# A hybrid encoder layer on eight cores: the first norm moved between the SSD output products, x2 rows kept in SBUF

**Profiler page.** The page is one execution under the profiler, slowest core; times in us unless marked ns, Lnnn a source line. Parts: engine busy times, 40 slices in busy tenths (PEclk is TensorE's granted clock), DMA queues, the critical chain, the costliest instruction groups (busy, mean ns, idle before and its releaser), DMA issues.

```text
span 3057.9 us, 58969 instructions; the slowest of 8 cores (3046.7 to 3057.9 us)
## 1 busy us (share of the span) xinstructions
PE 2754.4 (90%) x17500; PEld 1419.2 (46%) x17810; DVE 1778.6 (58%) x3836; ACT 1487.5 (49%) x4060; POOL 1157.7 (38%) x1570
## 2 busy tenths in 40 slices
PE   3967779999999999999999999999999999998977
PEld 2434434555445544455445544455445544454433
DVE  4645628674387537775387536775387636764231
ACT  2545516654266534665266534665266534664231
POOL 1036631354504562155503562154503562154501
PEclk9976689999999999999999999999999999999989
DMA  9987485796553355433553345433553354343534
GB/s 194 229 158 150 111 200 179 175 213 174 195 187 132 130 185 186 151 121 125 194 185 132 132 163 202 146 132 117 197 190 132 132 165 180 119 155 135 186 135 142
DMA packets 83285, 494.23 MB, mean 162 GB/s; under 512 B 10256, under 2 KB 10768, under 8 KB 34960
## 3 DMA queue, kind: packets, MB, share of 16 engines
q1 hardware_dynamic: 75312, 435.32, 41.7%
q0 software_dynamic: 7664, 55.12, 11.4%
HBM read 466.59 MB, written 79.45 MB: 179 GB/s over the span
## 4 chain that ended last, share of the span: by engine, by line
PE 60%; DVE 12%; DMA 11%; issue 10%; ACT 5%; POOL 1%; SPq 0%; DVEq 0%; ACTq 0%; POOLq 0%
PE psf L498 36%; PE psf L737 13%; DMA yp<-s_xb 2%; DMA wb_xbc<-s_wsl 2%; DMA s_wsl<-wb_gat 2%; DMA s_wsl<-w_xbc 2%; PE psf L790 1%; DVE s_HD L1468 1%; PE psf L788 1%; DMA s_wsl<-w_ada 1%; PE psf L649 1%; DVE s_VT L1264 1%; DMA s_wsl<-wb_so 1%; DVE s_xn L1248 1%; DVE s_bc L1479 1%
## 5 line engine op out<-in xcount | busy, mean ns | idle before, releaser
L498 PE MATMUL psf<-s_uT,s_wsl 128*128 128x512 bf16 x3493 | 798.8, 385 | 78.9 <-DVE s_bc L1481 28.1
L498 PEld LDWEIGHTS psf<-s_uT,s_wsl 128*128 128x128 bf16 x3584 | 349.2, 99 | 507.5 <-issue 117.4
L498 PE MATMUL psf<-s_VT,s_wsl 128*128 128x512 bf16 x1964 | 466.1, 380 | 7.2 <-DVE s_VT L1264 2.8
L737 PE MATMUL psf<-s_wsl,s_HD 128*128 128x512 bf16 x1977 | 468.4, 380 | 3.9 <-issue 0.9
L1185 ACT ACTIVATE s_E<-psf,s_da 128x128 f32<-128x128 f32 x1024 | 291.9, 368 | 228.4 <-PE psf L790 225.7
L1851 POOL TENSOR_TENSOR s_xg<-s_xs_all,s_wts 128x256 bf16<-128x256 bf16 x256 | 162.3, 634 | 611.5 <-DVE s_wts L1624 611.1
L1873 POOL TENSOR_TENSOR s_zs_all<-s_ybf,s_zs_all 128x256 bf16<-128x256 bf16 x256 | 176.8, 691 | 504.3 <-DVE s_ybf L1657 504.1
L1638 DVE TENSOR_TENSOR s_Mg<-s_E,psf 128x512 bf16<-128x512 f32 (+1 forms) x264 | 176.5, 668 | 253.0 <-ACT s_E L1185 251.2
L498 PEld LDWEIGHTS psf<-s_VT,s_wsl 128*128 128x128 bf16 x2048 | 194.3, 98 | 201.3 <-issue 7.5
L737 PEld LDWEIGHTS psf<-s_wsl,s_HD 128*128 128x128 bf16 x2048 | 196.1, 98 | 196.1 <-issue 2.4
L1017 ACT ACTIVATE s_HD<-psf,s_colp 128x512 f32<-128x512 f32 x256 | 195.5, 783 | 182.8 <-PE psf L498 137.3
(11 more groups left out here) (277 smaller groups left out, 4309.4 us busy)
## 6 DMA issues: line engine op xcount, KB each, us to landing
s_wsl<-wb_xbc SPq DMA_DIRECT2D x56, 1024.0 KB, 5.6
s_wsl<-wb_up SPq DMA_DIRECT2D x56, 1024.0 KB, 4.8
s_wsl<-wb_dn SPq DMA_DIRECT2D x56, 1024.0 KB, 4.9
s_xb<-xp SPq DMA_DIRECT2D x64, 512.0 KB, 4.5
s_wsl<-wb_z SPq DMA_DIRECT2D x28, 1024.0 KB, 5.5
s_wsl<-wb_gat SPq DMA_DIRECT2D x28, 1024.0 KB, 6.2
s_wsl<-wb_so SPq DMA_DIRECT2D x28, 1024.0 KB, 7.7
x_scr<-s_xb SPq DMA_DIRECT2D x32, 512.0 KB, 6.9
```

Source lines behind the costliest of these rows:

```text
L498: inst = e.matmul(out, lhsT=l, rhs=r, start=(i == 0), stop=(i == n - 1))
L737: inst = e.matmul(bank[j][0:nt, 0:512], lhsT=HD_[:, fc, o:o + nt], rhs=state["W"][:, kk, :], start=(fc == 0), stop=(fc == 31))
```

**Starting point.**

- time, 3 runs: median 3068.4 us, 3063.2 to 3471.37 us
- the profiled execution: 3058.95 us, span of its slowest core 3057.9 us
- cores of that execution: 3046.7 to 3057.9 us, mean granted clock 0.960 to 0.964
- TensorE (PE) busy: 2754.4 us, 90% of the span
- VectorE (DVE) busy: 1778.6 us, 58%
- ScalarE (ACT) busy: 1487.5 us, 49%
- GpSimd (POOL) busy: 1157.7 us, 38%
- moved by DMA: 494.23 MB, mean 162 GB/s

**Task.**

```python
def encoder_layer(x, ...):
    u = rms_norm(x, g_pre_mix) * (1 + sc1) + sh1            # the first norm
    proj = u @ w_in                                          # z, xBC, dt, pool input, gates
    ...
    xbc_c, conv_state = causal_dwconv(conv_hist, xbc, conv_w, conv_b)
    y, h_final = ssd_chunked(xs, dt, a, bm, cm, h0g)
    y_ssd = (yg * g_ssd_norm) @ w_ssd_out                    # "so"
    y_pool = einsum(pm, w_pool_group) * pool_scale           # "pl"
    gate_ssd, gate_pool = split(sigmoid(gates))              # "gat"
    mix = (gate_ssd * y_ssd + gate_pool * y_pool) @ w_o      # "wo"
    x = x + gt1 * rms_norm(mix, g_post_mix)                  # "x2"
    v = rms_norm(x, g_pre_mlp) * (1 + sc2) + sh2             # the second norm
    hdn = square(relu(v @ w_up))
    x = x + gt2 * rms_norm(hdn @ w_down, g_post_mlp)         # "fin"
```

**Modification.** The first norm of t1 is done in `gates_and_output` of the tile in front of it, between the eight pairs of "so" and "pl" products, and no longer in the scan before. The scale, the transposes and the eviction of one 128-row block each stand behind a numbered product. ScalarE takes the row statistics after the gate evictions. The "r" rows stay in their buffers from the first residual to the second, so that neither the store of x2 to DRAM nor its reload is left, and a step has two kinds of rows instead of three. The finished rows are stored in the next step, one after another, with weight loads between them, and only the later row load waits for the stores to be done. In tile 0 the two casts of the output projection's blocks are issued after products 1 and 3, not 3 and 5.

```diff
-    xseq = [("n", tiles[T], j) for T in range(min(2, NT)) for j in range(len(tiles[T].subs))]
+    xseq = [("n", tiles[0], j) for j in range(len(tiles[0].subs))]
     for t, t1, t2 in steps():
         if t is not None:
+            if t1 is not None:
+                xseq += [("n", t1, j) for j in range(len(t1.subs))]
             xseq += [("r", t, j) for j in range(len(t.subs))]
-            if t2 is not None:
-                xseq += [("n", t2, j) for j in range(len(t2.subs))]
-            xseq += [("f", t, j) for j in range(len(t.subs))]
...
+    N1T_AT = {1: 0, 2: 1, 4: 2, 5: 3}
+    N1_SCALE_AT = {0: 0, 1: 1, 2: 2, 3: 3}
+    N1_EVICT_AT = {2: 0, 3: 1, 5: 2, 6: 3}
...
     # TensorE, gates_and_output(t, t1), in the loop over dc
+                    if t1 is not None and dc in N1T_AT:
+                        norm_transposes(t1, N1T_AT[dc], "n1t", "xn1")
...
     # ScalarE, behind the gate evictions
+            for j in range(len(t1.subs)) if t1 is not None else ():
+                norm_stats(t1, j, 1)
...
     # VectorE, in the loop over dc
+                if t1 is not None:
+                    if dc in N1_EVICT_AT:
+                        norm1_evict(t1, N1_EVICT_AT[dc])
+                    if dc in N1_SCALE_AT:
+                        norm_scale(t1, N1_SCALE_AT[dc], "xn1")
...
     # GpSimd
-                if T == 0 and dc in (3, 5):
-                    cast_in(n_so + 4 + (dc - 3) // 2)
+                if T == 0 and dc in (1, 3):
+                    cast_in(n_so + 4 + dc // 2)
...
-            row = xb("f", t, j)
+            row = xb("r", t, j)
             pool.wait_ge(S["fm0"], at("fm0", T, j))
-            x_loaded(pool, "f", t, j)
+            pool.wait_ge(S["x2"], at("x2", T, j))
+            pool.wait_ge(S["xn2"], at("xn2", T, j))
...
     # the sync engine, gate and output stage
                 w_next(4)
-                x_upto("r", t, 0)
...
+                f_row = lambda j: store(xidx[("r", t.ti - 1, j)]) if t.ti else None
                 if t.ti:
                     w_next(1)
-                x_upto("r", t, 1)
+                f_row(0)
+                f_row(1)
                 sp.wait_ge(S["st"], at("st", t.ti, t.lk))
...
                 if t.ti:
                     w_next(1)
+                f_row(2)
+                f_row(3)
+                w_next(1)
+                x_upto("n", t1, 3)
+                w_next(3)
+                x_upto("r", t, 1)
+                if t.ti:
+                    w_next(1)
                 x_upto("r", t, 2)
-                w_next(2)
+                if t.ti:
+                    w_next(1)
                 x_upto("r", t, 3)
-                w_next(4)
+                if t.ti == 0:
+                    w_next(2)
...
     # the sync engine, scan: no rows between the weights any more
             if t is not None:
-                w_next(3)
-                x_upto("n", t2, 3)
-                w_next(5)
-                x_upto("f", t, 0)
-                w_next(2)
-                x_upto("f", t, 1)
-                w_next(2)
-                x_upto("f", t, 2)
-                w_next(2)
-                x_upto("f", t, t.lj)
-                w_next(2)
+                w_next(16)
```

More of the change, by code:

```diff
@@ L156, in build_once @@
     gs_scr = dscr("gs_scr", [2, 128, D], F32)
-    x2_scr = dscr("x2_scr", [NP_TOK, D], F32)
     ident_b = sb([128, 128], BF16, "ident_b")
@@ L311, in y_rows @@
         return yp_d[r:r + t.subs[j], :]
-    def x2_rows(t, j):
-        return x2_scr[t.row0 + t.offs[j]:t.row0 + t.offs[j] + t.subs[j], :]
     def steps():
@@ L433, in s_sum_src @@
         return s_t if n == 3 else s_sq
-    def n1_at(t, t2, i, phase):
-        m = i - (21 if t is None else 0)
-        return m // 3 if t2 is not None and m >= 0 and m % 3 == phase and m // 3 < len(t2.subs) else None
     def head_at(t, i):
         return HEAD[(i - 2) // 3] if t is None and i >= 2 and (i - 2) % 3 == 0 and (i - 2) // 3 < len(HEAD) else None
+    N1T_AT = {1: 0, 2: 1, 4: 2, 5: 3}
+    N1_SCALE_AT = {0: 0, 1: 1, 2: 2, 3: 3}
+    N1_EVICT_AT = {2: 0, 3: 1, 5: 2, 6: 3}
     n_gat0 = fresh[("gat", 0)]
@@ L554, in gate_features, with gates_and_output @@
                 feature(t, "gat", gb, W, cc, ("ge", t.ti, 4 * gb + cc))
-        def gates_and_output(t):
+        def gates_and_output(t, t1):
             T, TT = t.ti, t.n
@@ L832, in scan_and_mlp @@
                     unit(t, u)
-                nj_ = n1_at(t, t2, i, 2)
-                if nj_ is not None:
-                    norm_transposes(t2, nj_, "n1t", "xn1")
                 if i >= 1:
@@ L858, in pe_program @@
             if t is not None:
-                gates_and_output(t)
+                gates_and_output(t, t1)
             if t1 is not None:
@@ L1195, in scan_and_mlp @@
                         unit(t, u)
-                    nj_ = n1_at(t, t2, i, 1)
-                    if nj_ is not None:
-                        norm_stats(t2, nj_, 1)
                     for u in slots[i][1]:
@@ L1691, in scan_and_mlp @@
                         unit(t, u)
[L1692 to L1700, removed]
                     for u in slots[i][1]:
@@ L1936, in store @@
             slot, nt = n % NX, t.subs[j]
-            sp.wait_ge(S["x2" if kind == "r" else "fin"], at("x2" if kind == "r" else "fin", t.ti, j))
+            sp.wait_ge(S["fin"], at("fin", t.ti, j))
             n_st[slot] += 1
             stored[n] = 16 * n_st[slot]
-            dst = x2_rows(t, j) if kind == "r" else y_rows(t, j)
-            e.dma_start(out=dst, in_=xbuf[slot][0:nt, :]).then_inc(S[f"xst{slot}"], 16)
+            e.dma_start(out=y_rows(t, j), in_=xbuf[slot][0:nt, :]).then_inc(S[f"xst{slot}"], 16)
         def x_upto(kind, t, j):
@@ L1959, in x_upto @@
                         sp.wait_ge(S[f"xst{n % NX}"], stored[n - NX])
[L1960 to L1969, removed]
+                e.dma_start(out=xbuf[n % NX][0:nt, :], in_=x_rows(tt, jj)).then_inc(S[f"xl{n % NX}"], 16)
         def gate_row_in(r):
@@ L2018, in sp_program @@
                 e.dma_start(out=phS[:], in_=poolT_d).then_inc(S["s_lps"], 16)
-                w_next(3)
-                x_upto("n", t2, 0)
-                w_next(1)
-                x_upto("n", t2, 1)
+                w_next(4)
                 e.dma_start(out=s_hst, in_=h0T_d).then_inc(S["s_lh"], 16)
@@ L2026, in sp_program @@
                 gate_row_in(1)
-                w_next(1)
-                x_upto("n", t2, 2)
-                w_next(4)
-                x_upto("n", t2, 3)
+                w_next(5)
                 sp.wait_ge(S["s_hc"], at("s_hc"))
@@ L2040, in sp_program @@
                 gate_row_out(3)
+                for j in range(4):
+                    x_upto("n", t2, j)
                 w_next(9)
@@ L2045, in sp_program @@
             elif t1 is not None:
-                w_next(6)
-                x_upto("n", t2, 0)
-                w_next(2)
-                x_upto("n", t2, 1)
-                w_next(2)
-                x_upto("n", t2, 2)
-                w_next(2)
-            if t is not None:
-                w_next(3)
-                x_upto("n", t2, 3)
-                w_next(5)
-                x_upto("f", t, 0)
-                w_next(2)
-                x_upto("f", t, 1)
-                w_next(2)
-                x_upto("f", t, 2)
-                w_next(2)
-                x_upto("f", t, t.lj)
-                w_next(2)
+                w_next(12)
+            if t is not None:
+                w_next(16)
             if t1 is not None and t1.last:
```

**Estimate beforehand.** TensorE was taken to bound the kernel where the change acts, so only its waits could be gained: 10 + 7 + 4 + 5, about 26 us of 3068.4, giving 3042 us, between 3015 and 3066.

**Effect.** The edit saved 0.57% of the run time.

The changed kernel takes 3052.93 us in the median of its runs against 3068.4 us; the ratio to the kernel before is 0.9943, 95% interval 0.9931 to 0.9955, which is 17.5 us less (the two medians are 15.5 us apart).

The account below looks back on a forecast made before the run.

Parts of the forecast that it names:

- 4 + 5 us: Middle tiles: 4 us from the transposes' 6.0 us of waits for xn, 5 us from scan waits such as xs_all.
- the transposes themselves only move: First norm's transposes, moved from the scan to the output stage: no gain or loss counted for them.
- The gate blocks: Gate stage: with stores merely queued, the second block goes out some 8 us earlier; 10 of 16.0 us of waits gained.
- keeps its time: Gate stage: the block ahead of the earlier-issued one is released by TensorE, so its time stays; no gain counted.
- The earlier casts: Tile 0: first output-projection block's cast asked for two products earlier; 7 of the 10.8 us of that wait gained.
- x2's way through memory had no cost of its own: x2 round trips through memory: their cost for TensorE is already in the counted waits; no separate gain.
- The feared other side: Output stage: VectorE returns product banks late or waits for x rows; 3 us per tile, gate waits unchanged, about 3085 us.

**Why the prediction was right in size and wrong in its parts.**

The forecast was 3042 us, 26 us less than before; measured were 17.5 us less, inside the range, and within 2% as it was held likeliest. That the sum came near is luck in part: a gain that was sized too small and one that was left out met a loss that was not foreseen.

- The main cause of the gain, by the stages of TensorE, is the first norm's new place. The scan with its MLP products shrank by 25.0 us over all steps: 1040.0 us before, and 1015.0 to 1016.1 us in each of the six kernels with the norm moved. The head shrank by 8.8 us. The transposes cost the output products 1.8 us in each of seven steps, 12.6 us, so the move is worth about 21 us before what is told below of the banks. TensorE had waited in the scan for VectorE. With some 10 us of VectorE work gone from each scan, its waits for xn fell from 6.0 to 1.1 us and those for the group-normed rows (xs_all) from 13.8 to 7.2 us on one core. The forecast had 4 + 5 us for this in the middle steps; net of six tiles' transposes it was about 14. This term was sized too small by over a third.
- The head was left out. TensorE waited 18.2 us for xn there before the change and 11.1 after it, since tile 1's norm had stood in the head's scan too.
- A step that failed was "the transposes themselves only move". Their time moved, 1.8 us a step. But they also take four places in the ring of eight PSUM banks, which shifts every later product until the MLP's restart at bank 0. The first MLP product of each step met a bank that ScalarE was still reading: 12.6 us of new waits in 7 places, of up to 1.93 us. Behind 17 of the 24 longer waits on four cores the granted clock was low as well; behind one of them the 16 matmuls took 5.20 us at a granted clock of 0.69, and 3.61 us before the change. The projections grew by 12.6 us, which took back over half of what the norm's place had gained. With four ring places skipped ahead of the projections, and nothing else altered, they fell by 10.5 us and the kernel took 0.991 of the time before; with only the shift added to the kernel before, it was 14 us slower, most of it in waits behind the residual products.
- The gate blocks: forecast 10 of 16.0 us. The mechanism was right for the second block of a step: when the stores were merely queued, its waits fell from 5.5 us to none on the mean core. The step that failed is that the first block "keeps its time". It is issued as early as before, but now with two stores right behind it, and takes 6.8 us to land where it took 6.2; its waits rose from 9.7 to 13.7 us. The gate stage shrank by 2.3 us, or 5 us in two later kernels with the same order. The term was two to four times too large, also because the 16.0 us were those of one core, and the mean core had 15.2.
- The earlier casts: forecast 7 of 10.8 us. The wait for the first output-projection block fell from 8.5 to 5.7 us on the mean core. Two kernels that differ in the place of the casts alone have 8.6 and 4.9 us. The term was about twice too large.
- That x2's way through memory had no cost of its own was right: with it put back alone the kernel took 0.995 of the time before, beside 0.9943 without it, though 33.6 MB are moved again.
- The feared other side, VectorE late with the product banks, did not come: TensorE was busy in all 55 us of the stretch with the output products, with VectorE busy in 29.78 of them.

How much of the 17.5 us belongs to the norm's place and how much to the queue stays open, since the stages and the times of whole kernels do not agree. With the norm moved, the old order of stores and the old casts, one traced execution was 9 us shorter than before on the mean core, the mean core over all eight executions 3.4 us shorter, and the ratio, which goes by the slowest core, was 1.0022, so no gain. With the new order and the new casts in place, and x2 still going through memory, the mean core was another 13.0 us shorter, where the traced stages show 7.5. With two stores waited for in a row ahead of each weight block the ratio was 1.0097. So the norm's place frees the most time in TensorE's stages, but the kernel as a whole was faster than before only with the new order of stores and the casts beside it.

**What to carry to other kernels.**

Before work that takes turns in a ring of buffers is moved, count the places that it takes, and look where each later user lands, above all where a ring restarts: its duration alone does not price the move. When a change gains less than its parts, compare sums by stage over all cores first; a gain of 25 us and a loss of 12.6 us show at once there, and the page's shares hide both. Then check the parts against whole runs, by the mean core too, as the slowest core of one execution can differ from the next by 20 us. Traffic that no wait names was not worth removing for time here. Waiting for a store in the queue that also issues the weights cost 27 us in the gate stage, where the block behind it was needed at once, and nothing in the scan.

**What was not expected of the hardware.**

A short wait can cost nearly twice itself: 1.93 us of waiting were followed by 16 matmuls that took 1.59 us more than the same ones after no wait, at a granted clock of 0.69 where it was 1.00. Waits of the same length elsewhere were followed by 3.61 us at 1.00; what decides between the two is not shown.

A transfer that is issued at the same moment can land later, depending on what is queued behind it. With two stores right behind it the first gate block of a step took 6.7 to 6.8 us in the mean of three kernels, with one store 6.2 to 6.4 us in three others.

VectorE adds of 128x1 take 0.15 us as a rule, but 2.34 us in the residual stage of the kernel before, beside GpSimd's row adds. The timeline of core 0:

```profile
1170.52 4.66 POOL L1823 TENSOR_TENSOR s_xb<-s_xb,s_HD 128x1024 f32<-128x1024 f32 x2 [6.46 <-DVE s_HD L1451]
...
1172.85 2.34 DVE L1444 TENSOR_TENSOR s_ssB<-s_ssA 128x1 f32<-128x1 f32 x1 [0.37 <-ACT s_junk L884]
```

GpSimd's pair ends at 1175.18 us and the small add at 1175.19. The Trainium skill, page "SBUF — State Buffer", section "SBUF: two separate sides", says that a VectorE operation with two inputs in SBUF and a GpSimd operation that reads SBUF take turns on a shared port pair, each for a whole instruction; the two ends 0.01 us apart agree with that. VectorE frees the banks of the residual products behind this add, and there the shifted ring of the kernel before lost its time. Whether the slow add is a cause of that loss was not tested.
